# A decoder layer on one core: another order in the input stage, value requests split in the attention stage, late vectors stored by ScalarE, and a few moves beside them

## The edit

Six edits. (1) `stage_in`: in a regular step TensorE turns the operands of tile s-2 before it turns the low-rank rows of tile s-1, and VectorE copies the low-rank result after the norm of the second head group, except for prompt tiles 0, 3 and 7, where it stays ahead of it. The steps of the sample tile and of the one behind it have orders of their own; in the last steps the late weights' products and requests are spread between the roots and copies. (2) The late vectors are stored by ScalarE in four requests instead of by SyncE in eight. (3) `all_scores`: VectorE's first two copies of turned cached keys come ahead of heads 4 to 7. (4) `attend`: ScalarE requests only the first piece of the values and the bias; SyncE requests the others. (5) Later key and value pieces are requested once the bias has landed. (6) `sample_mla`: a one-element exponential stands ahead of the last exponentials.

```diff
@@ stage_in, scalar
-            for step in range(NTT + 2):
-                norm_x(step + 2)
-                ...
-                    roots(t, (0, 1, 2))
-                take(step, 0)
-                ...
-                elif step == NTT:
-                    for k in range(4, KD):
-                        act.wait_ge(s_lm, k - 3)
-                        late_weights(k)
-                ... (operands of tile step-2, then roots (3,), take 1, values, roots (4, 5), take 2, roots (6,), take 3, take 4)
+            for step in range(NTT + 2):
+                t, prev = step - 1, step - 2
+                if step == SHORT:
+                    norm_x(step + 2)
+                    roots(t, (0, 1, 2))
+                    operands(prev, {})
+                    roots(t, (3,))
+                    for g in range(4):
+                        take(step, g)
+                    values(t)
+                    take(step, 4)
+                    roots(t, (4, 5))
+                    norm_x(step + 3)
+                    take(step + 1, 0)
+                    roots(t, (6,))
+                elif step == SHORT + 1:
+                    ...
+                elif step < NTT:
+                    norm_x(step + 2)
+                    if t >= 0:
+                        roots(t, (0, 1))
+                    take(step, 0)
+                    ...
+                    operands(prev, {1: lambda: roots(t, (2,))})
+                    ...
+                elif step == NTT:
+                    roots(t, (0,))
+                    late_again(4)
+                    roots(t, (1, 2))
+                    late_again(5)
+                    roots(t, (3,))
+                    values(t)
+                    operands(prev, {1: lambda: roots(t, (4,)), 3: lambda: late_again(6), 5: lambda: roots(t, (5,))})
+                    late_again(7)
+                    roots(t, (6,))
+                else:
+                    operands(prev, {})
+            late_vectors(act, (0, 1, 2, 3))
@@ stage_in, sync
-            for b in range(2):
-                sp.wait_ge(s_lmod, b + 1)
-                for j in range(4):
-                    ...
-                    sp.dma_start(T["mod"][:, a:a + 512], pr[(NTT - 3) % 3][32 * j:32 * j + NC9, late(2 + b)]).then_inc(G["s_tail"], 16)
@@ stage_in, tensor
-                project(step, 0)
-                low_rank_turn(step - 1)
-                turn_operands(step - 2)
-                project(step, 1)
-                low_rank(step - 1)
-                project(step, 2)
-                project(step, 3)
-                project(step, 4)
-                if step == NTT - 1:
-                    for k in range(4):
-                        late_modulation(k)
+                if step == SHORT:
+                    project(step, 0)
+                    project(step, 4)
+                    low_rank_turn(step - 1)
+                    turn_operands(step - 2)
+                    low_rank(step - 1)
+                elif step == SHORT + 1:
+                    project(step, 0)
+                    project(step, 1)
+                    project(step, 2)
+                    turn_operands(step - 2)
+                    low_rank_turn(step - 1)
+                    project(step, 3)
+                    low_rank(step - 1)
+                    project(step, 4)
+                elif step < NTT:
+                    project(step, 0)
+                    turn_operands(step - 2)
+                    low_rank_turn(step - 1)
+                    project(step, 1)
+                    low_rank(step - 1)
+                    for g in (2, 3, 4):
+                        project(step, g)
+                    if step == NTT - 1:
+                        for k in (0, 1):
+                            late_modulation(k)
                 elif step == NTT:
+                    low_rank_turn(step - 1)
+                    late_modulation(2)
+                    low_rank(step - 1)
+                    late_modulation(3)
+                    turn_operands(step - 2)
                     for k in range(4, KD):
                         late_modulation(k)
+                else:
+                    turn_operands(step - 2)
@@ stage_in, vector (mix)
+                at_once = t in (0, SHORT - 1, NTT - 1)
+                ...
+                if at_once:
+                    low_rank_copies()
                 dve.wait_ge(s_e, 5 * t + 5)
                 norm([(v3(qkd[k][0:R, 0:512]), slice(0, 8), "g_dsa_q"), ...
+                if not at_once:
+                    low_rank_copies()
@@ all_scores, every wait for the last stores of stage_in
-            sp.wait_ge(G["s_tail"], 16 * 19)
+            sp.wait_ge(G["s_tail"], 16 * 15)
@@ all_scores, vector
             for h in range(4):
                 head(h)
+            evac(0, 0)
             dve.wait_ge(s_wc, 1)
             ...
             dve.sem_inc(s_ws, 1)
+            evac(0, 2)
             for h in range(4, 2 * LEAD):
                 head(h)
-            evac(0, 0)
-            evac(0, 2)
@@ attend, sync
             keys(0)
             keys(1)
+            values(sp, 1)
             queries(1)
+            sp.wait_ge(s_bi, 16)
             keys(2)
+            values(sp, 2)
             keys(3)
+            values(sp, 3)
@@ attend, scalar
-            for x, (a, b) in enumerate(pieces):
-                for g, name in enumerate(("vm", "vd")):
-                    act.dma_start(V[g][:, a:b, :], ...).then_inc(s_vv[x], 16)
-                if x == 0:
-                    act.dma_start(bias[:, :, :], ...).then_inc(s_bi, 16)
+            values(act, 0)
+            act.dma_start(bias[:, :, :], ...).then_inc(s_bi, 16)
@@ sample_mla, scalar
             root(NCG - 1)
+            act.activation(ujunk[:, 0:1], epst[:, 0:1], ACT.Exp).then_inc(s_et, 1)
+            act.wait_ge(s_et, 1)
             exps(NP2 - 1)
```

More of the change, by code:

```diff
@@ L423, in stage_in, with late_vectors @@
     NROOT = 7
+    SHORT = order.index(NT)
+    def late_vectors(eng, js):
+        eng.wait_ge(s_lmod, 2)
+        for j in js:
+            eng.dma_start(T["mod"][:, 2048:6 * D].rearrange("r (b j n) -> j r b n", b=2, j=4)[j],
+                          pr[(NTT - 3) % 3][32 * j:32 * j + NC9, 1024:2048].rearrange("r (b n) -> r b n", b=2)).then_inc(G["s_tail"], 16)
     xp, xs = T["x_prompt"][0], T["x_sample"].rearrange("b s d -> (b s) d")
@@ L492, in _ @@
                             sp.dma_start(pr[t % 3][32 * j:32 * j + NC9, late(b)], T["b_ada"][:, a:a + 512].to_broadcast([NC9, 512])).then_inc(s_lb, 16)
-            for b in range(2):
-                sp.wait_ge(s_lmod, b + 1)
-                for j in range(4):
-                    a = 2048 * (b + 1) + 512 * j
-                    sp.dma_start(T["mod"][:, a:a + 512], pr[(NTT - 3) % 3][32 * j:32 * j + NC9, late(2 + b)]).then_inc(G["s_tail"], 16)
         @block.scalar
@@ L544, in late_weights, with operands, values, late_again @@
                               ).then_inc(s_lw[k % 4], 16)
+            def operands(t, between):
+                if t < 0:
+                    return
+                if t:
+                    act.wait_ge(s_rd, t)
+                for b in range(8):
+                    act.wait_ge(s_tT, 8 * t + b + 1)
+                    if b < 4:
+                        act.activation(tq[0:QK, 4 * b:4 * b + 4, :], pt[b % 2][0:QK, :].rearrange("p (a q) -> p a q", a=4),
+                                       ACT.Copy).then_inc(s_te, 1)
+                    else:
+                        m = 4 if b < 7 else 1
+                        act.activation(td[:, 4 * (b - 4):4 * (b - 4) + m, :], pt[b % 2][:, 0:m * P].rearrange("p (a q) -> p a q", a=m),
+                                       ACT.Copy).then_inc(s_te, 1)
+                    if b in between:
+                        between[b]()
+            def values(t):
+                act.wait_ge(s_q, t + 1)
+                if t >= 2:
+                    act.wait_ge(s_rd, t - 1)
+                act.activation(vm[t % 2][0:R_[t], :], pv[0:R_[t], :], ACT.Copy).then_inc(s_vc, 1)
+            def late_again(k):
+                act.wait_ge(s_lm, k - 3)
+                late_weights(k)
             act.sem_inc(s_ss, 2)
@@ L549, in _ @@
             for step in range(NTT + 2):
-                norm_x(step + 2)
-                t = step - 1
-                if 0 <= t < NTT:
+                t, prev = step - 1, step - 2
+                if step == SHORT:
+                    norm_x(step + 2)
                     roots(t, (0, 1, 2))
-                take(step, 0)
-                if step == NTT - 1:
-                    late_weights(0)
-                elif step == NTT:
-                    for k in range(4, KD):
-                        act.wait_ge(s_lm, k - 3)
-                        late_weights(k)
@@ L561, in _ @@
[L561 to L573, removed]
@@ L574, in _ @@
-                t = step - 1
-                if 0 <= t < NTT:
-                    roots(t, (3,))
[L577 to L589, removed]
+                    operands(prev, {})
```

(74 more changed lines are left out.)

## What the kernel has to compute

```python
mod = (silu(c) @ w_ada + b_ada)                  # six vectors per request
h = rms_norm(x, g_attn_norm) * (1 + scale_a) + shift_a
q_lat, kv_lat, kr_raw, q_d, k_d, v_d, q_i, k_i, w_i = split(h @ w_in)
q = rms_norm(q_lat, g_q_lora) @ w_q_up           # low-rank query
q_nope = rms_norm(q[..., :64], g_mla_qn)
q_rope = rope(rms_norm(q[..., 64:], g_mla_qr), pos)
c_kv = rms_norm(kv_lat, g_kv_lora)
k_rope = rope(rms_norm(kr_raw, g_mla_kr), pos)
q_d, k_d = rms_norm(q_d, g_dsa_q), rms_norm(k_d, g_dsa_k)
# heads A: softmax((q_nope . k_nope + q_rope . k_rope) * scale) over all earlier keys, times values
# heads B: the 256 best keys by sum_h w_i * relu(q_i . k_i), then
#          softmax(q_d . k_d * scale + bias[distance]) over those, times v_d
```

## The kernel as it stood

| | before |
|---|---|
| time, median of 3 runs | 2746.91 us (2741.06 to 2747.26) |
| the profiled execution: time, span | 2746.29 us, 2744.5 us |
| TensorE matmul busy | 2444.8 us (89%) |
| VectorE, ScalarE busy | 1498.4 us (55%), 1083.3 us (39%) |
| mean DMA rate | 187 GB/s |
| mean granted TensorE clock | 0.954 |
| input stage, its last part and hand-over | about 36 to 475 us of the span |
| prompt attention begins | about 1298 us |

### Profiler output for the unedited kernel

The page is one execution under the profiler, slowest core; times in us unless marked ns, Lnnn a source line. Parts: engine busy times, 40 slices in busy tenths (PEclk is TensorE's granted clock), DMA queues, the critical chain, the costliest instruction groups (busy, mean ns, idle before and its releaser), DMA issues. The chain is left out here.

```text
span 2744.5 us, 45735 instructions
## 1 busy us (share of the span) xinstructions
PE 2444.8 (89%) x15326; PEld 1394.2 (51%) x15326; DVE 1498.4 (55%) x3819; ACT 1083.3 (39%) x2334; POOL 333.3 (12%) x389
## 2 busy tenths in 40 slices
PE   6998995879989889896788989999699999999967
PEld 2443442548878778785556654435233333333323
DVE  1556553657878878786788858368111111111147
ACT  1223221558879678795555541122011111111111
POOL 0000000210101010000132213101011001111025
PEclk9999997989999999998899999999899999999988
DMA  9123048722219022211410037512999989999858
GB/s 349 34 78 86 22 145 265 264 94 74 77 55 371 35 82 73 81 52 42 132 36 22 17 105 251 184 72 83 403 357 355 415 363 422 393 369 379 328 214 320
DMA packets 198376, 514.57 MB, mean 187 GB/s; under 512 B 24685, under 2 KB 107951, under 8 KB 166588
## 3 DMA queue, kind: packets, MB, share of 16 engines
q1 hardware_dynamic: 146592, 325.09, 32.4%
q0 software_dynamic: 27488, 122.89, 12.1%
q10 hardware_dynamic: 24132, 64.49, 6.1%
HBM read 743.11 MB, written 94.90 MB: 305 GB/s over the span
## 5 line engine op out<-in xcount | busy, mean ns | idle before, releaser
L3187 PE MATMUL routed_ex_pG<-dispatch_exWG,routed_ex_XT 128*64 128x512 f32 (+1 forms) x1792 | 401.4, 602 | 19.7 <-DMA routed_ex_WG<-in_w_e_gu 14.8
L2218 DVE TENSOR_REDUCE ssqc<-SQ 128x8 f32<-128x512 f32 x516 | 346.2, 683 | 106.8 <-ACT SQ L2021 92.7
L1929 PE MATMUL eK<-WA,LT 128*128 128x272 f32 x1032 | 325.7, 398 | 0.0
L1926 PE MATMUL eK<-dWkv,LT 128*128 128x256 f32 x1032 | 314.2, 387 | 12.0 <-ACT SQ L2021 11.5
L2021 ACT ACTIVATE SQ<-eK 128x512 f32<-128x512 f32 x516 | 292.2, 603 | 52.0 <-PE eK L1929 36.5
L3282 DVE TENSOR_TENSOR routed_ex_sg<-routed_ex_sg,routed_ex_pG 128x256 f32<-128x256 f32 x56 | 23.6, 421 | 478.5 <-ACT routed_ex_sg L3238 478.5
L3187 PEld LDWEIGHTS routed_ex_pG<-dispatch_exWG,routed_ex_XT 128*64 128x64 f32 (+1 forms) x1792 | 113.7, 125 | 300.2 <-issue 300.2
L1929 PEld LDWEIGHTS eK<-WA,LT 128*128 128x128 f32 x1032 | 199.4, 193 | 28.6 <-DVE numc L2217 0.5
L1926 PEld LDWEIGHTS eK<-dWkv,LT 128*128 128x128 f32 x1032 | 187.7, 193 | 46.7 <-ACT SQ L2021 16.7
L3208 PE MATMUL routed_ex_pY<-routed_ex_WD,routed_ex_AT 128*32 128x512 f32 (+1 forms) x1344 | 204.2, 596 | 0.5 <-DMA routed_ex_WD<-in_w_e_down 0.5
L3187 PE MATMUL routed_ex_pG<-routed_ex_WG,routed_ex_XT 128*32 128x512 f32 x896 | 201.0, 601 | 0.0
(11 more groups left out here) (627 smaller groups left out, 3866.6 us busy)
## 6 DMA issues: line engine op xcount, KB each, us to landing
dispatch_exWG<-in_w_e_gu SPq DMA_DIRECT2D x216, 1024.0 KB
routed_ex_WD<-in_w_e_down SPq DMA_DIRECT2D x168, 1024.0 KB, 27.2
routed_ex_WG<-in_w_e_gu SPq DMA_DIRECT2D x108, 1024.0 KB
s_yblk<-routed_ex_Y ACTq DMA_DIRECT2D x56, 512.0 KB
s_yblk<-zrows SPq DMA_DIRECT2D x20, 1024.0 KB, 14.3
ada_Win<-in_w_ada ACTq DMA_DIRECT2D x8, 2048.0 KB
ada_Wada<-in_w_ada SPq DMA_DIRECT2D x8, 1024.0 KB, 11.0
dispatch_exWG<-in_w_e_gu SPq DMA_DIRECT2D x4, 2048.0 KB, 9.9
```

The lines of the kernel that those rows point to most:

```text
L1926: pe.matmul(pK[kn % 3][:, 512 + z:512 + z + HK], key, Wkv[:, 4:8, 0:NOPE], start=True, stop=True)
L1929: pe.matmul(pK[kn % 3][:, z:z + HK + 16], key, WA[:, pr, :], start=True, stop=True).then_inc(s_KN, 1)
L2218: dve.tensor_reduce(ssqc[cg % 2][:, n - 1 - tau, :], SQ[kn % 4].rearrange("p (h d) -> p h d", h=H), AX.X, ALU.add).then_inc(s_red, 1)
L3187: m = pe.matmul(pG[u][r, :], XT[u][:, k, r], WG[v][:, k, :], start=(k == 0), stop=(k == KD - 1))
```

## Measured

The kernel now needs 0.76% less time.

| | before | after |
|---|---|---|
| time, median (range) | 2747.26 us (2741.06 to 2754.54), 7 runs | 2729.65 us (2724.58 to 2733.91), 7 runs |
| ratio | | 0.9924, 95% interval 0.9906 to 0.9941 |
| the first profiled execution: span | 2744.5 us | 2725.7 us |
| TensorE matmul busy | 2444.8 us | 2451.1 us |
| mean granted TensorE clock | 0.954 | 0.953 |

The changed kernel is 17.6 us faster by the medians. TensorE is busy longer than before although its products are the same; that is a first hint of where a part of the forecast went.

The account below looks back on a forecast made before the run. TensorE, rarely resting in these stages, was taken to bound the kernel, with what a stage's last instructions hold up. Terms of 10, 7, 4 and 5 us sum to 26 us, so 2721 us, range 2707 to 2737.

Parts of the forecast that it names:

- The middle of the input stage: Input stage: TensorE's 9.8 us wait for a copy and 5.4 us at low-rank turns shrink; 10 us of 15 taken.
- TensorE's 9.8 us: Input stage: next projection waits for the sample tile's last-group copy, behind ScalarE's roots waiting for VectorE; copy moved ahead.
- The other term of this sum: Input stage: waits of the low-rank turns, 5.4 us, shrink because the operands' turns come first.
- The end of the input stage: ScalarE's 10.1 us in late-weight requests goes partly, most of SyncE's 6.5 us of late stores goes; 7 us taken.
- The index scores: TensorE's 7.0 us wait for a copy shrinks as it moves ahead of four heads; 4 us taken.
- The prompt attention: First exponential, behind nine requests, made TensorE wait 8.7 us; now three are ahead; 5 us taken.
- the one foreseen: Prompt attention: bias usable only after it lands and GpSimd's 2.35 us addition has run, at 1312.4.
- The rival with 42 us: Input stage: held-back low-rank copies cost TensorE 7 us in six tiles, ending at 2763 us; slower by over 0.3%: 0.04.
- the sum's silence on the stages that are not edited: Whole kernel: the 26 us sum has terms only for edited places, none for time changes in unedited stages.
- The one-element exponential: Sample attention: the small exponential ahead of the last exponentials was counted as nothing.

## Review

### Why the prediction came out in its range, and which of its steps were wrong

The forecast was 26 us, 2721 us. Measured were 17.6 us, 2729.65 us (ratio 0.9924, interval 0.9906 to 0.9941, that is 16 to 26 us). The stages below are measured between instructions that both kernels have, as means of two profiles of each kernel. The main cause of the gain is the input stage: with its new order and its late stores alone the kernel took 2734.62 us against 2749.6 us, and from the first transposed tile to the next stage's first product its trace has 424.8 us, against 441.9 us, the mean of two profiles of before: 17 us. With all the other parts alone it took 2746.55 us, a ratio of 0.999 (0.9974 to 1.0006).

- **The middle of the input stage, 10 us forecast: 11.3 us measured, for another reason than named.** The prediction put TensorE's 9.8 us down to the place of one copy behind ScalarE's roots. With that copy alone moved, the time did not change (ratio 0.9998, 0.9983 to 1.0013), and TensorE waited 9.69 us a little later for VectorE's rows of the sample tile, VectorE being busy for 7.84 us of them. VectorE's chain of norms through two tiles was what bound: the sample tile gives TensorE little to do and VectorE a full round. The new order gives TensorE projections first and asks for VectorE's rows afterwards. The orders of the two steps around the sample tile alone took 7.5 us off (375.3 us for the stretch instead of 382.8); there TensorE waited 5.3 us for VectorE one step later. The other edits of the input stage brought the rest; they were not tried one by one. The other term of this sum, 5.4 us of waits of the low-rank turns, went, and 3.2 us of longer waits for the copies of the operands came.
- **The end of the input stage, 7 us forecast: 8.0 us measured.** With the late stores alone moved to ScalarE this end was 5.3 us shorter; the rest came with the new order, up to the limit that the late weights set: VectorE now waits 9.85 us for their products, and these for the weights to land.
- **Not forecast: the hand-over costs 2.1 us.** The next stage's first two requests take 1.67 and 1.13 us instead of 0.40 and 0.50. With the stores alone moved, the hand-over took 7.8 us, and in the changed kernel with SyncE's eight stores put back it was 5.5 us again, so it belongs to that edit.
- **The index scores, 4 us forecast: 4.5 us measured, but not from that edit alone.** The earlier copies without the new input stage left the stage at 139.3 us: TensorE got its copy and waited 4.0 us for the second queries instead. With the whole change except that SyncE sent the late stores in eight requests as before, it took 139.0 us and waited 4.4 us in the same place. With the copies put back in the changed kernel it took 138.4 us. Only both together give 135. In the kernel after, the request for those queries goes out 1.0 us after the first gather of cached keys (462.01 and 461.05 us), without the moved stores 2.6 us after it (479.56 and 476.98); that this order makes the difference was not tried.
- **The prompt attention, 5 us forecast: 4.4 us measured, and 4.6 us with those parts alone.** The limit was the one foreseen: the bias and GpSimd's addition.
- **The rival with 42 us, the held-back low-rank copies, did not come about.** It priced a wait of TensorE of 7 us in each of six tiles. In the kernel after TensorE waits 1.2 us for these copies in all, in two waits.
- **The step that failed is the sum's silence on the stages that are not edited.** The five edited stretches give 26.1 us together, what was forecast. That they meet the forecast so closely is in part luck: the hand-over's 2.1 us were made up by the input stage, and the index scores' gain hung on an edit elsewhere. But the first profile of the kernel after spent 8.2 us more in the sample attention than the first of the kernel before, for the same instructions and one small exponential. In eleven profiles of nine kernels this stage took 678 to 687 us and 37 to 62 us of it at 1.2 GHz instead of 2.4; its length less half of that time was 655 to 660 us in all of them. The unchanged kernel alone took 678.3 and 686.4 us. So the length of this stage follows TensorE's granted clock, and the long form does not need the change. The one-element exponential, which the prediction counted as nothing, shows no effect: length less half of the half-clock time averaged 656.9 us in the five profiles with it and 657.5 in the six without.

What TensorE did before its clock fell can be read from 40 us in the middle of the stage, between two pairs of sequences, and from the stretch that follows. The columns are length, busy time of TensorE, of its weight loads, of VectorE, ScalarE and GpSimd, then granted clock, DMA share and GB/s; first the kernel before, then its second profile:

```profile
920.30:960.30 40.00, 31.36 (x147) 25.05 (x145) 33.52 (x78) 23.83 (x49) 0.70 (x2) 0.91 0.00 1
...
1000.30:1130.30 130.00, 125.00 (x661) 107.15 (x662) 109.99 (x287) 116.23 (x246) 10.79 (x12) 1.00 0.16 54
```

```profile
919.50:959.50 40.00, 32.23 (x143) 25.67 (x142) 32.58 (x76) 22.99 (x46) 0.00 (x0) 0.83 0.00 1
...
999.50:1129.50 130.00, 124.65 (x657) 106.48 (x656) 107.10 (x278) 115.81 (x242) 10.78 (x12) 1.00 0.15 51
```

Where TensorE is busy 125 of 130 us the clock stays whole. Where it pauses (busy 31 or 32 of 40 us) it falls for a while, and for how long differs between two executions of one program. The Trainium skill, in "TensorE: Matmul & The Clock Gate", Part 1 ("What's actually happening"), says that the window in which the gate watches TensorE runs freely and is not reset when a kernel starts, and that the same kernel therefore varies from run to run. The traces agree on the variation, 0.91 and 0.83 in the same 40 us; the window itself they do not show.

Left open is whether the change has a hand in that clock. Five profiles with the whole new order of the input stage averaged 684.8 us in the sample attention, six without it 680.8 us; with a scatter of 8 us inside one kernel this proves neither.

A clock that was lower over the whole run does not explain why the medians differ by 17.6 us and not by 26.1: the granted clock averaged 0.951 in the seven timed runs of the changed kernel, and 0.950 in 45 runs of the kernel before that were timed beside the experiments. That is about 267 us at half clock per run after the change and 275 before, 8 us less. But in the edited stretches the two profiles of the kernel after have 95 and 94 us at half clock, those of the kernel before 114 and 122, some 23 us less. The stages that are not edited then have more of it after the change, by an estimated 15 us, from these figures. The eleven lengths of the sample attention grow by 0.37 us for each microsecond at half clock; at 0.37 to 0.5 us the 15 are worth 5 to 8 us, which is most of what lies between the stretches' 26.1 us and the medians' 17.6 us. Whether the change brings this about, and how, no run shows.

### What to carry to other kernels

A wait names the last thing that was missing, not the chain that made it late: before pricing its removal, ask what the same engine will wait for next, and where the engine behind it stands. A stage that is not edited can give or take several microseconds between two executions, so a sum of edits of some 20 us is best checked stage by stage, between instructions that both traces have, with a second profile of each kernel. Two edits can be worth something only together: here the earlier copies uncovered a wait for a transfer, and that wait was absent once the late stores had moved.

### What the runs showed of the hardware

SyncE's first two requests of a stage took 1.67 and 1.13 us right behind the store of the transposed operands, and 0.40 and 0.50 us where eight small stores lay between. In the slow case ScalarE's stores went out beside that large one, so which of the two slowed the requests is not separated. One program at the same work differed by 8.1 us in one stage of 680 us, with 37.1 and 61.7 us of it at half clock and VectorE and ScalarE busy for the same time, as much as the end of the input stage gained (8.0 us).
